# Five moved transfers and copies, and a weight ring of six places, in a two-layer hybrid decoder

### Which function is being tuned?

```python
for l in range(2):                       # D_MODEL 1024, D_FF 2816
    h = rmsnorm(x, norm1_g[l])
    proj = h @ w_in[l]                   # u_pool 512 | u_ssm 512 | gate_pool 1024 | gate_ssm 1024
    y_pool = pool_mixer(u_pool)          # causal means of windows 2/4/8/16, minus the token, 128->256 per group
    y_s = ssm_mixer(u_ssm)               # 32 groups x 16 channels, 64 complex states each, scan over the tokens
    zz = gelu(y_s) @ w_glu[l]
    y_ssm = zz[..., :1024] * sigmoid(zz[..., 1024:])
    x = x + (sigmoid(gate_pool) * y_pool + sigmoid(gate_ssm) * y_ssm) @ w_out[l]
    h2 = rmsnorm(x, norm2_g[l])
    g, v = split(h2 @ w_up[l])
    x = x + (gelu(causal_dwconv3(g)) * v) @ w_down[l]
y = rmsnorm(x, norm_f_g)                 # and the last states of pooling, SSM and convolution
```

### What does the change do?

Five transfers or copies stand elsewhere: the stores of `o_pp` and `o_psn` come after the stores and loads of x; `wP` is loaded with the first weights for layer 0, and in the up stage of u = 2 for layer 1 (before: after the first gate tile); the GLU weights 0 to 2 are loaded after down tiles 6, 8 and 10 and number 3 after the first gate tile (before: all four after down tile 3); the final norm of layer 1's units stands at m = 1 of the next tail (before: m = 2); and the samples' initial state is copied into `H` after step 8 of the SSM, under a semaphore of its own, so that the output pieces no longer wait for the whole sample state.

```diff
@@ -32,7 +32,7 @@
 V_N1, V_N2, V_NF, V_PSC, V_SSD, V_CW, V_CB, V_END = 0, 16, 32, 40, 56, 64, 196, 240
 NTM = TBP + NSM
 CB = CH + NSM
-NRING = 4
+NRING = 6
 
 
 class Alloc:
@@ -100,7 +100,7 @@
 def pe_order():
     def mixer_tail(v):
         for m in range(KT):
-            if m == 2 and v - 1 >= NBLK:
+            if m == 1 and v - 1 >= NBLK:
                 yield ("norm", "f", v - 1)
             yield ("w", "gate", v, m)
             for k in ("z2", "gp", "yp", "gs", "z1"):
@@ -142,7 +142,7 @@
 
 
 def build_program():
-    nc = bass.Bass("TRN2", target_bir_lowering=False)
+    nc = bass.Bass("TRN2", target_bir_lowering=False, dynamic_dma_scratch_size=8192)
 
     def dram_in(n, s):
         return nc.dram_tensor(n, list(s), F32, kind="ExternalInput").ap()
@@ -390,6 +390,7 @@
     s_bx = sem("dve_bin_out")
     s_hp = sem("dve_H")
     s_hsn = sem("dve_hs_new")
+    s_hs0 = sem("dve_H_samples")
     s_pt = sem("pe_toep_cout")
     s_y8 = sem("act_Y8")
     s_yst = sem("dve_ysT")
@@ -559,10 +560,6 @@
                 e.wait_ge(s_pt, 4 * (v + 1))
                 load_tables(1, s_tld)
                 load_toep(1, s_tld)
-            if v < NU and is_last(v):
-                e.wait_ge(s_usn, lay(v) + 1)
-                e.dma_start(out=o_pp[:, lay(v)], in_=uh[:, :, 1:16]).then_inc(s_opp, 16)
-                e.dma_start(out=o_psn[:, lay(v)], in_=usn[:]).then_inc(s_opp, 16)
             nt = 2 * half(u)
             for m in range(KT):
                 if l == 0:
@@ -573,6 +570,10 @@
                     e.dma_start(out=y_allT[m * 128:(m + 1) * 128, b * TBP:b * TBP + nt], in_=X[u % 2][:, m, 0:nt]).then_inc(s_xs[u % 2][m // 2], 16)
             if u + 2 < NU:
                 load_x(u + 2)
+            if v < NU and is_last(v):
+                e.wait_ge(s_usn, lay(v) + 1)
+                e.dma_start(out=o_pp[:, lay(v)], in_=uh[:, :, 1:16]).then_inc(s_opp, 16)
+                e.dma_start(out=o_psn[:, lay(v)], in_=usn[:]).then_inc(s_opp, 16)
         e.wait_ge(s_out, 32 * L)
         e.wait_ge(s_ohs, 16 * L)
         e.wait_ge(s_ohp, 16 * L)
@@ -601,13 +602,18 @@
             e.dma_start(out=wr[i % NRING][:], in_=w_dram[kind][lay(u), k]).then_inc(s_w[i % NRING], 16)
             if i == NRING - 1:
                 e.dma_start(out=Sel[:], in_=sel_d).then_inc(s_sel, 16)
-            if kind == "gate" and k == 0 and blk(u) == 0:
-                if u > 0:
-                    e.wait_ge(s_pm, 40 * u)
-                e.dma_start(out=wP[:], in_=pool_w[lay(u)]).then_inc(s_wp, 16)
-            if (kind == "dn" and k == 3 and u + 1 < NU) or (kind == "gate" and k == 0 and u == 0):
+                e.dma_start(out=wP[:], in_=pool_w[0]).then_inc(s_wp, 16)
+            if kind == "up" and k == 12 and u + 1 == NBLK:
+
+                e.wait_ge(s_pm, 40 * NBLK)
+                e.dma_start(out=wP[:], in_=pool_w[1]).then_inc(s_wp, 16)
+            if kind == "gate" and k == 0 and u == 0:
                 for m in range(4):
-                    load_glu(u + 1 if kind == "dn" else 0, m)
+                    load_glu(0, m)
+            if kind == "dn" and u + 1 < NU and k in (6, 8, 10):
+                load_glu(u + 1, (k - 6) // 2)
+            if kind == "gate" and k == 0 and u > 0:
+                load_glu(u, 3)
             if kind == "gate" and k >= 4:
                 load_glu(u, k)
 
@@ -739,7 +745,7 @@
             elif lay(v) == 0:
                 e.wait_ge(s_t0t, 16)
             if is_last(v):
-                e.wait_ge(s_hsn, lay(v) + 1)
+                e.wait_ge(s_hs0, lay(v) + 1)
             side(0, s_y8, 4 * v + i + 1)
             side(1, s_y8, 4 * v + i + 1)
             for gg in range(8):
@@ -1009,7 +1015,7 @@
             if v == 0:
                 e.wait_ge(s_set, 1)
             for m in range(KT):
-                if v - 1 >= NBLK and m == 2:
+                if v - 1 >= NBLK and m == 1:
                     root("f", v - 1)
                 if m >= 2:
                     e.wait_ge(s_mg, 8 * v + m - 1)
@@ -1416,9 +1422,6 @@
 
         def sample_state(v):
             cb = chunks(v)
-            e.wait_ge(s_h0, 16 * (lay(v) + 1))
-            e.tensor_copy(out=H[:, :, :, CH:cb], in_=h0s[:]).then_inc(s_dc, 1)
-            tick()
             a1r, a1i, m7r, m7i = sml[:, 3, :], sml[:, 4, :], sml[:, 5, :], sml[:, 6, :]
 
             def bb(ap):
@@ -1461,6 +1464,9 @@
                 scan(v, 0, k - 5)
             elif k in (7, 8):
                 turn_out(v, 0, k - 7)
+                if k == 8 and is_last(v):
+                    e.wait_ge(s_h0, 16 * (lay(v) + 1))
+                    e.tensor_copy(out=H[:, :, :, CH:CB], in_=h0s[:]).then_inc(s_hs0, 1)
             elif k in (9, 10, 12, 13):
                 turn_in(v, 2 + (k - 9) // 3, ((k - 9) % 3) % 2)
             elif k in (14, 15):
@@ -1564,9 +1570,9 @@
                     if m == 0:
                         square("f", v - 1, 6)
                         square("f", v - 1, 7)
-                    if m in (3, 4):
+                    if m in (2, 3):
                         for i in range(4):
-                            scale("f", v - 1, 4 * (m - 3) + i)
+                            scale("f", v - 1, 4 * (m - 2) + i)
                 if v == 0 and m in (1, 3, 5):
                     pool(0, (m + 1) // 2)
                     if m == 5:
```

### What did one profiled run look like?

One profiled execution on the slowest core, in us unless ns is written; L12 is line 12 of the kernel. 1 busy time (PEld: TensorE's weight loads), 2 busy tenths in 40 slices (PEclk: granted clock), 3 DMA queues, 4 the chain that ended last, 5 costly groups with the idle time before them and its releaser, 6 DMA issues.

```text
span 1931.9 us, 31340 instructions; the slowest of 8 cores (1913.1 to 1931.9 us)
## 1 busy us (share of the span) xinstructions
PE 1711.5 (89%) x11672; PEld 1092.5 (57%) x11680; DVE 1131.6 (59%) x1538; ACT 604.8 (31%) x778; POOL 183.9 (10%) x350
## 2 busy tenths in 40 slices
PE   3447899999999898899997999999899899989976
PEld 1224566666666465566654666666566566646643
DVE  7896458644558643468732557834557835556612
ACT  3534533322333211333320333332333222323300
POOL 1000011011011011000010101011000011001100
PEclk8758899999999899999998999999899999989987
DMA  8717697699476499675589866576767558636793
GB/s 190 147 56 185 146 129 109 98 159 193 88 123 107 78 178 199 132 121 102 92 97 115 195 99 114 102 126 108 184 102 119 99 98 129 148 60 109 109 71 87
DMA packets 138082, 237.00 MB, mean 123 GB/s; under 512 B 77328, under 2 KB 77456, under 8 KB 136336
## 3 DMA queue, kind: packets, MB, share of 16 engines
q0 software_dynamic: 49824, 167.56, 57.1%
q1 hardware_dynamic: 88112, 67.44, 13.6%
HBM read 366.16 MB, written 28.63 MB: 204 GB/s over the span
## 4 chain that ended last, share of the span: by engine, by line
PE 66%; DVE 15%; DMA 11%; issue 4%; ACT 3%; SPq 1%; DVEq 0%; ACTq 0%; POOL 0%; POOLq 0%
PE pm L838 13%; PE pm L843 12%; PE pm L860 11%; PE pm L770 9%; DMA wr<-down_tiles 5%; PE pm L708 5%; PE pm L804 5%; PE pm L779 4%; DVE T L1117 2%; PE pside L690 2%; DVE cb L1120 2%; DMA scrx<-X 2%; DMA X<-scrx 1%; DVE Z L1117 1%; DMA wP<-pool_w 1%
## 5 line engine op out<-in xcount | busy, mean ns | idle before, releaser
L838 PE MATMUL pm<-h,wr 128*128 128x346 bf16 (+1 forms) x2112 | 346.5, 316 | 19.2 <-DVE a_ff L1117 14.0
L860 PE MATMUL pm<-a_ff,wr 128*128 128x344 bf16 (+1 forms) x2112 | 328.1, 320 | 23.8 <-DMA wr<-down_tiles 23.8
L843 PE MATMUL pm<-h,wr 128*128 128x344 bf16 (+1 forms) x2112 | 335.6, 311 | 0.0
L1120 DVE SCALAR_TENSOR_TENSOR cb<-pm,vecs,cb 128x688 f32<-128x688 f32 (+1 forms) x264 | 247.7, 938 | 141.5 <-ACT cb L1084 94.9
L860 PEld LDWEIGHTS pm<-a_ff,wr 128*128 128x128 bf16 x2112 | 211.4, 100 | 139.5 <-issue 26.8
L838 PEld LDWEIGHTS pm<-h,wr 128*128 128x128 bf16 x2112 | 202.2, 98 | 139.3 <-issue 31.1
L843 PEld LDWEIGHTS pm<-h,wr 128*128 128x128 bf16 x2112 | 206.0, 98 | 109.9
L770 PE MATMUL pm<-h,wr 128*128 128x344 bf16 (+1 forms) x1536 | 250.3, 318 | 19.7 <-ACT tz L1018 19.7
L770 PEld LDWEIGHTS pm<-h,wr 128*128 128x128 bf16 x1536 | 153.2, 100 | 102.3 <-issue 21.6
L1100 ACT ACTIVATE cb<-cb 128x688 f32<-128x688 f32 (+1 forms) x132 | 103.1, 781 | 336.4 <-DVE cb L1120 336.4
L1117 DVE TENSOR_TENSOR a_ff<-cb,pm 128x688 bf16<-128x688 f32 (+1 forms) x132 | 115.5, 875 | 87.9 <-ACT cb L1100 66.9
(11 more groups left out here) (174 smaller groups left out, 1527.0 us busy)
## 6 DMA issues: line engine op xcount, KB each, us to landing
wr<-up_tiles POOLq DMA_DIRECT2D x132, 512.0 KB, 6.1
wr<-down_tiles POOLq DMA_DIRECT2D x66, 512.0 KB, 8.2
wr<-gate_tiles POOLq DMA_DIRECT2D x48, 512.0 KB, 10.0
wr<-u_tiles POOLq DMA_DIRECT2D x24, 512.0 KB, 6.4
wG<-glu_tiles POOLq DMA_DIRECT2D x48, 256.0 KB, 11.3
wr<-out_tiles POOLq DMA_DIRECT2D x24, 512.0 KB, 6.2
X<-x_tT SPq DMA_DIRECT2D x16, 344.0 KB, 9.2
scrx<-X SPq DMA_DIRECT2D x16, 344.0 KB, 20.1
```

The source lines that it names most:

```text
L838: ins = e.matmul(p_g[:, hi, 0:n + 2], lhsT=wt[:, k, 0:128], rhs=h2[:, k, hi * n:hi * n + n + 2], start=k == 0, stop=k == KT - 1)
L843: ins = e.matmul(p_v[:, hi, 0:n], lhsT=wt[:, k, 128:256], rhs=h2[:, k, 2 + hi * n:2 + hi * n + n], start=k == 0, stop=k == KT - 1)
L860: ins = e.matmul(pt[:, hi, 0:n], lhsT=wt[:, f % 16, :], rhs=a_ff[:, k, hi * n:hi * n + n], start=k == 0, stop=k == FT - 1)
L1120: return e.scalar_tensor_tensor(out=out, in0=a, scalar=s, in1=c, op0=op0, op1=op1)
```

### How long did it take before?

| what | value |
|---|---|
| time, three runs | 1922.07, 1927.93, 1928.43 us; median 1927.93 |
| profiled execution | 1933.78 us; span of its slowest core 1931.9 us |
| spans of the eight cores | 1913.1 to 1931.9 us, mean granted clock 0.940 to 0.948 |
| TensorE matmul, busy | 1711.5 us, 89% |
| VectorE, ScalarE, GpSimd, busy | 1131.6 us (59%), 604.8 us (31%), 183.9 us (10%) |
| DMA, GpSimd's queue | 167.56 MB, 57.1% of 16 engines' span |
| DMA, SyncE's queue | 67.44 MB, 13.6% |

### What happened to the run time?

The edit saved 1.1% of the run time.

| | before | after |
|---|---|---|
| time, median | 1926.57 us | 1905.83 us |
| ratio of the runs after to those before, 95% interval | | 0.9894 [0.9868, 0.992] |
| profiled execution, spans of the eight cores | 1913.1 to 1931.9 us | 1870.4 to 1902.6 us |
| mean granted clock of the cores | 0.940 to 0.948 | 0.944 to 0.956 |

The kernel is about 20 us faster, not 48. The ratio rests on runs of 1899.15, 1904.19 and 1907.46 us; a fourth, in which one die ran at a lower clock, is in the median only. In the profiled executions core 4 became 61.5 us faster and core 7 only 24.2 us: the cores now lie 32 us apart and not 19, and the slowest one is the metric. Which core that is differs from run to run: core 7, cores 2 and 3, and core 1 in the three runs named.

What follows compares the result with a forecast made beforehand. The prediction took TensorE to bound the kernel and summed gains of 18 + 6 + 11 + 11 + 2 = 48 us to a forecast of 1880 us, with 1850 to 1914 us in 8 of 10 cases.

Steps and rivals of the forecast that it cites:

- last down projection, by two more ring places: Last block's down projection: two more tiles asked for before the stage begins win back 18 of 23 us lost.
- other down stages: Down stages of the other blocks: they hold about half of 23.8 us of waits for down tiles, 6 us counted.
- the wait for the pooling weights: TensorE waits 11.3 us for the pooling weights; loaded during the up stage they cost nothing, a gain of 11 us.
- x earlier: stores ahead of small outputs, final norm one step earlier: Gate matmuls wait 19.7 us for ScalarE, whose squares need the next block back from DRAM; earlier x gives 11 us.
- sample state copied early: Early copy removes 13.2 us of waits, but VectorE does the same work and the next matmuls need it: 2 us.
- The forecast's way to the other side: Smaller scratch stalls the weight queue: waits for down tiles double (+24 us), other gains halve (-12 us), giving 1940 us.

### Why was the prediction wrong: the time came back in the next tail?

The forecast was 48 us off 1928 us, by five terms; 20 us were measured (ratio 0.9894). Units 0 to 2 are the blocks of layer 0, units 3 to 5 those of layer 1, and x is the running sum that a unit reads, adds to and stores. TensorE's work on a unit is told in stages: the up and the down projection, and the tail (GLU, gates and pooling, here without the output projection). In the terms of the eight cores' median stages, in us:

| term | forecast | measured |
|---|---|---|
| last down projection, by two more ring places | -18 | 69.8 to 52.4 us: -17.4 |
| other down stages (-6) and the wait for the pooling weights (-11) | -17 | unit 1 57.0 to 52.9, unit 2 73.3 to 52.5 us: -24.9 |
| x earlier: stores ahead of small outputs, final norm one step earlier | -11 | tail 2 -7.0, tail 4 -0.9, tail 3 +20.7: +12.8 |
| sample state copied early | -2 | up stages of units 1 and 4: -6.1 |

**The main cause** of the small gain: the 20.8 us that the down stage of unit 2 gave were given back in the tail behind it, which grew from 63.8 to 84.5 us in the median (63.2 to 70.0 before, 71.5 to 90.8 after, by core). That tail needs x of unit 4, which can be loaded only when x of unit 2 has been stored; SyncE's queue issues those stores after two stores of convolution state made of 2816 pieces of 64 bytes and 2816 of 8 bytes, and on the slowest core it stood 50.56 us at the second of them and 26.80 us at the first store of x. With these two stores issued behind x, and nothing else changed, that tail took 61.7 us and the ratio was 0.9805 (38 us of 1939.5 on that chip). On another chip again the change gave 0.9849 [0.9784, 0.9914] and the kernel with the two stores moved (and one store in long runs in their place) 0.9728 [0.968, 0.9775], 53 us of 1944.29: without the hold the change gains about as much as was forecast.

**The step that failed** is the third term, 11 us for an earlier x, where the three tails together became 12.8 us longer. The prediction followed the stores of x in the unit where `o_pp` and `o_psn` stood ahead of them, and there it held: the tail of unit 2 lost 7.0 us. It did not ask what would end last in the tail of unit 3 once the down weights and `wP` were on time. The trace before had shown it: on core 7 the queue stood 39 us at `o_cp`, the second state store, in that stage, and x of unit 4 was complete 50 us after the tail had begun, about when TensorE, itself late, needed it. After the change it was complete 71 us after the tail's begin, and TensorE waited 23.7 us. A wait that is hidden by another was taken for no wait.

**The gain of the ring depends on the moves.** Six places alone changed nothing (1.0004 [0.998, 1.0027]): the down stages of units 1, 2 and 5 lost 5.6, 20.8 and 17.4 us, and the tails of units 2, 3 and 4 grew by 12.1, 31.5 and 4.3 us. The moves with four places gave 0.5% (0.9947), both together 1.1%. What the moves give with six places is mostly shorter tails (19.1, 10.8 and 5.2 us): x comes early enough for part of the ring's gain to be kept. Which of the five moves does this was not run singly.

**The pooling weights** gave nothing on top of the ring: six places alone took the down stage of unit 2, which holds their wait, from 73.3 to 52.5 us, as far as six places and the moves together; the moves with four places took it to 67.1 us.

**The final norm one step earlier** gave nothing in the change (tail of unit 4 78.7 to 77.8 us), although the stores of finished output ahead of x began 7.1 us earlier in it (median 23.0 and not 30.1 us after its start): from the first of these stores to the last landed load of x it now took 38.1 us, not 32.8. With four places and the same moves that tail took 73.3 us, and with six places and no moves 83.0 us: the ring costs about 4 us there and the moves give 5. In the change the output weights are asked for while x is stored and loaded, and their median landing went from 6.2 us (core 4) to 13.7 us (core 7). That these loads delay x is argued from that; it was not shown by a run that moves them alone. With the state stores moved the same stretch took 44.5 us and the tail of unit 4 83.5 us; why is not known.

**The sample state** was under-sized: 13.2 us of waits went away, and 8.3 us came back as waits of the up stages for `a_ff`, VectorE's output (14.0 to 22.3 us), as foreseen; the two stages kept 6.1 us, not 2.

**The slowest core** shows less than the medians, whose terms add up to 35.6 us. How long the queue stands differs by core: the tail of unit 3 took 71.5 us on the core that finished first and 86.4 us on the one that finished last, which is 15 of the 32 us between them (19 us before).

**The forecast's way to the other side**, a weight queue that stalls on the halved scratch, was not met: no wait for down tiles is left on the slowest core, and the six-place ring with that scratch and no moves ran every down stage at 51.3 to 52.5 us in the median. (With the state stores moved as well, a wait for down weights of up to 9.4 us came back in the last down stage, on some cores.)

On the small pieces the Trainium skill ("DMA: Bandwidth & Descriptors", "Why small descriptors are slow (HBM only)") says that every packet and descriptor carries a fixed cost. The trace agrees in direction: 198 KB in 1584-byte runs landed in 3.3 to 4.6 us by core, and as small pieces in 65.5 and 104.3 us on the slowest core. But the 64-byte pieces landed in 5.3 us on another core, so the pieces alone do not set the time. The same page ("Issuing engines are not separate DMA queues") calls the sequencer's time for an issue usually small against the transfer; here it was 50.56 us for a transfer of 22 KB that took 104.3 us to land, which is not small, and the measurement decides.

### What carries over to other kernels?

Before a wait is counted as a gain, ask what the engine will meet next: follow each later input of that stage (here x: stored, its place freed, loaded) to the time at which it arrives, and take the gain only up to there. On a queue that issues in program order, put transfers that somebody waits for ahead of outputs in small pieces, or store those in long runs. A deeper prefetch and the order of the other queue belong together: here the deeper prefetch gave nothing while x came late on the other queue.

### What was not expected of the hardware?

The issue of one small store held SyncE's queue for 50.56 us (63.05 us with six places and no moves), where most issues take 0.3 to 0.6 us. The hold is not tied to that store: on one core it was issued in 1.96 us, and the eight stores of x behind it took 85.95 us. Nor does it need the six places: with four places and the moves, `o_cp` and the stores of x took 96 to 105 us to issue on three cores and 10 to 19 us on the other five.
